# Eight of the first block's table-v rows, four beside the merge and four beside the output projection, taken out of the stage of table u

### What is the reference?

```python
def block(args):
    xb, ib, gb = args                     # 128 rows, their 128 expert numbers and gates
    a = jax.nn.gelu(jnp.einsum('ted,td->te', u[ib], xb), approximate=False)
    return jnp.einsum('te,ted->td', gb * a, v[ib])
...
x = x + merge(b_pool, b_fox, b_mem, gates, w_up_pool, w_up_fox, w_up_mem, w_out)
x = x + peer_ffn(rms_norm(x, norm_ffn_g), w_peer_q, peer_subkeys, peer_u, peer_v)
```

### What was edited?

Two constants grow by four each; the number of jobs left to the stage of table u follows from them.

```diff
-        JOBS_Z, JOBS_M, JOBS_O = 158, 20, 36
+        JOBS_Z, JOBS_M, JOBS_O = 158, 24, 40
```

### Where does the old version spend its time?

How to read it: one execution, slowest core, us unless ns; L and a number is a source line. 1 busy time by engine, 2 the same in 40 slices (tenths; PEclk the granted TensorE clock), 3 DMA queues, 4 the chain that set the end, 5 groups by cost and what they waited for, 6 DMA issues and landing times. The chain is left out here.

```text
span 4019.3 us, 70034 instructions
## 1 busy us (share of the span) xinstructions
PE 3858.8 (96%) x26200; PEld 3682.5 (92%) x26200; DVE 3058.9 (76%) x4100; ACT 1421.3 (35%) x2062; POOL 1526.2 (38%) x1285
## 2 busy tenths in 40 slices
PE   7999999999999896999999999999999999999997
PEld 7999988999999774989899999999999999999997
DVE  6875167777777433878679999999987888888887
ACT  5884122222222222223333333333333333333332
POOL 0000022333323122234215556656566555555551
PEclk9999999999999898999999999999999999999999
DMA  7988888999999897889679889888899999999996
GB/s 268 344 312 299 288 290 329 349 370 377 361 368 372 296 378 278 295 316 353 252 262 335 327 324 331 314 299 306 296 410 334 337 346 345 345 345 340 347 345 255
DMA packets 333939, 1310.11 MB, mean 326 GB/s; under 512 B 46800, under 2 KB 103280, under 8 KB 264192
## 3 DMA queue, kind: packets, MB, share of 16 engines
q1 hardware_dynamic: 201616, 646.09, 43.7%
q0 software_dynamic: 106800, 629.71, 42.6%
q10 hardware_dynamic: 25344, 31.99, 2.2%
HBM read 1237.86 MB, written 69.77 MB: 325 GB/s over the span
## 5 line engine op out<-in xcount | busy, mean ns | idle before, releaser
L130 PE MATMUL acc<-x_hi,w_hi 128*128 128x448 f32 x1296 | 476.7, 368 | 11.6 <-DVE w_lo L119 7.0
L114 ACT ACTIVATE w_hi<-w_raw 128x1024 fp32r<-128x1024 f32 x242 | 256.1, 1060 | 627.2 <-DMA w_raw<-in_w_gate 269.2
L130 PE MATMUL acc<-x_lo,w_hi 128*128 128x448 f32 x1296 | 474.6, 366 | 0.0
L130 PE MATMUL acc<-x_hi,w_lo 128*128 128x448 f32 x1296 | 474.5, 366 | 0.0
L2405 POOL DMA_INDIRECT routes_scratch<-gate_sums,route x320 | 381.0, 1191 | 149.2 <-issue 89.8
L119 DVE TENSOR_TENSOR w_lo<-w_raw,w_hi 128x1024 fp32r<-128x1024 f32 x242 | 295.3, 1222 | 164.2 <-ACT w_hi L114 163.4
L2816 POOL TENSOR_TENSOR tile_full<-act_and_gate 128x320 f32<-128x320 f32 x120 | 318.9, 2657 | 243.1 <-DVE tile_lo L2920 195.8
L2172 ACT ACTIVATE w_hi_a<-w_raw 128x1024 fp32r<-128x1024 f32 x270 | 278.8, 1057 | 290.7 <-PE acc L2990 244.2
L2190 PE MATMUL acc<-h_hi,w_hi_b 128*128 128x320 f32 (+1 forms) x1152 | 367.5, 319 | 14.5 <-DVE w_lo_b L2180 14.5
L2190 PE MATMUL acc<-h_hi,w_hi_a 128*128 128x320 f32 (+1 forms) x1152 | 367.6, 319 | 6.3 <-DVE w_lo_a L2180 5.6
L2190 PE MATMUL acc<-h_lo,w_hi_b 128*128 128x320 f32 (+1 forms) x1152 | 365.9, 318 | 0.0
(11 more groups left out here) (525 smaller groups left out, 10408.9 us busy)
## 6 DMA issues: line engine op xcount, KB each, us to landing
w_raw<-in_w_peer_u SPq DMA_DIRECT2D x256, 512.0 KB, 5.4
w_raw<-in_w_peer_v SPq DMA_DIRECT2D x256, 512.0 KB, 5.7
w_first<-in_w_gate SPq DMA_DIRECT2D x96, 512.0 KB, 4.8
w_raw<-in_w_gate SPq DMA_DIRECT2D x96, 512.0 KB, 7.1
w_first<-in_w_z SPq DMA_DIRECT2D x66, 512.0 KB, 5.2
w_raw<-in_w_z SPq DMA_DIRECT2D x66, 512.0 KB, 7.9
k_ring<-in_cache_k SPq DMA_DIRECT2D x64, 512.0 KB, 7.6
v_ring<-in_cache_v POOLq DMA_DIRECT2D x64, 512.0 KB, 8.6
```

The costliest lines, as they stand in the source:

```text
L114: nc.scalar.activation(w_hi[:, j % 4, :], raw[:, j % 4, :], ACT.Copy).then_inc(q["hi"], 1)
L130: last = nc.tensor.matmul(dst, l_, r_[:, cc, 0:cn], start=(cc == first and p_ == 0), stop=(cc == last_c and p_ == 2))
```

### How fast was the old version?

| | before |
|---|---|
| median of three (lowest to highest) | 4005.16 us (4003.31 to 4030.86) |
| profiled execution: own time, span | 4020.99 us, 4019.3 us |
| TensorE busy over the span | 3858.8 us (96%) |
| VectorE busy | 3058.9 us (76%) |
| ScalarE busy, GpSimd busy | 1421.3 us (35%), 1526.2 us (38%) |
| mean traffic | 326 GB/s |

### What did the forecast say?

The prediction took TensorE to bound the kernel nearly everywhere, gathered rows mattering only where VectorE's late low halves starve it. Its terms, 0 + 3 + 1 - 1 = 3 us, led from 4005 to 4008 us, range 3999 to 4021 us.

### Faster or slower?

New time over old: 1.0023, so close to no change.

The change made the kernel slower by a quarter of a per cent: the ratio of its time to that of the kernel before is 1.0023, with a 95% interval of 1.0014 to 1.0033, which is 9.2 us (5.6 to 13.2) on the 4005.16 us of before. Over 22 executions each the medians are 4022.26 us after and 4010.4 us before, since those of before were timed again beside it.

A forecast was written before the change was run, and what follows sets the result against it.

The forecast's parts named there:

- one term three times too small: Output projection: of at most 15.6 us for four more rows, 3 us were expected to be lost.
- Table u gives nothing back: Table u, stripes 115 to 141: removing eight rows gives back about nothing; 1 us allowed at the change to table v.
- The merge has room: Beside the merge: four more rows fit in VectorE's time and the traffic, 0 to 2 us lost.
- The output projection: Beside the output projection: three buffers already at pace, VectorE falls behind with four more rows; 3 us of at most 15.6.
- The forecast way to clearly slower: Merge and output projection at the ring's pace, 31 us, plus 10 us of lower clock: 4046 us; over 1% slower: 0.03.

### Why the direction was right, and one term three times too small

**The main cause.** The change lost its 9.2 us beside the output projection, because there the rows pass through only three buffers. A buffer is asked for again only when VectorE has used its row, the gather then takes 9.2 us to land, and the row is used for 2.35 us: one row in (9.2 + 2.35) / 3 = 3.9 us. VectorE takes the rows in program order, so each late row holds up the next low half of the weights, and TensorE runs out. The stage, from the last low part of the merged branches to the first matmul of table u, grew as its rows did:

| rows there, buffers | first to last start of a row | the whole stretch |
|---|---|---|
| 36, three (before) | 147.0 us | 180.1 us |
| 40, three (the change) | 157.7 us | 190.0 us |
| 48, three | 181.5 us | 216.4 us |
| 40, four | 142.7 us | 182.7 us |
| 48, four | 160.9 us | 196.0 us |

It was shown by adding a fourth buffer of 8 KB a partition and changing nothing else: the change's 9.2 us (5.6 to 13.2) shrank to 1.2 us (-4.0 to 6.4), and with 48 rows the loss fell from 43 to 19 us. From 1799 to 1945 us VectorE's waits for landing rows went from 25.7 to 3.7 us, and of TensorE's seven waits for a low half, six were gone. The seventh, at the start of the stage, was 9.9 us in place of 4.0: the fourth buffer does not help the first row.

How large the loss must be can be counted only roughly. TensorE needs 10 us for a stripe (103 to 105 of its matmuls and transposes are recorded in 20 us, 52 to a stripe), so the 15 stripes that the rows are spread over last 150 us. In the trace with 48 rows there, 31 rows start in 120.9 us in the middle of the stage, one in 4.03 us; then 150 us have room for 37 rows, the change asks for three too many, 12 us, and 48 rows are 11 too many, 44 us. Over all 48 rows the pace is 181.5 / 47 = 3.86 us, which gives room for 38.9 rows, and 4 and 35 us. The counts span 4 to 12 us and 35 to 44 us; measured were 9.2 and 43 us in time, 9.9 and 36.3 us in the stretch. So the count holds for the order of size, and a closer agreement is luck.

How much of the loss is paid in TensorE's clock was not separated. The mean granted clock of the 22 executions of the change is 0.9825, and that of 31 executions of the kernel before, timed beside the first experiments, 0.9838; the difference, taken of 4010 us, is an estimate of 5 us. With the fourth buffer it was 0.9834, and 0.9835 for the kernel before beside it.

**Table u gives nothing back: right.** The prediction said that none of the eight rows leaves the stretch where VectorE holds up TensorE, since the schedule cuts only behind stripe 115. TensorE had 275 matmuls in 40 us there before and after, and the stage took 1123.1 us in place of 1123.9. VectorE's 3.5 to 6 us less in each 40, and the DMA share's fall from 1.02 to 0.96, came in a part that TensorE already filled.

**The merge has room: right as far as it can be measured.** Four rows more there alone made 2.8 us, with an interval of -1.2 to 6.8 that holds both zero and the 0 to 2 us forecast. In the trace of the whole change VectorE went from 116.4 to 124.2 busy us of 145 and TensorE stayed at 145.0.

**The output projection: the mechanism right, the size wrong.** The prediction saw that three buffers turn over once in 11.6 us, that 36 rows are already at that pace, and that the four more are worth at most 15.6 us. Then it took 3 us of them without a reason from a row. With the four rows moved to this stage alone the kernel was 10.4 us slower (5.6 to 14.8), and the stretch was 9.9 us longer in the trace of the change. The prediction also had VectorE rise to 126 busy us of 140 and the DMA share to near 1.0; they stayed at 115.7 and 0.92, as the ring let no more through, and came to 126.8 and 0.96 only with a fourth buffer. Having found the ring nearly full at 36 rows, it should have charged most of the four at the ring's pace. A little room was left: the 36 rows started one in 4.2 us (147.0 us over 35 steps), the 40 one in 4.04 us, and 10 us were lost, not 15.6. It forecast 4008 us; 9.2 us on the time before are 4014.4 us, inside its range of 3999 to 4021 us, but with a loss three times that of its sum.

**VectorE's own work, or traffic, as the limit: no.** Both were live rivals, since the stage showed VectorE busy 117 of 140 us and a DMA share of 0.92. With 48 rows, twelve of them cut from 2048 to 8 elements took 16.5 us of work from VectorE in 140 us, and its waits for rows grew by 15.5 us; the kernel was 36 us slower than before (26 to 47) in place of 43 (33 to 53). It is the waits that decide here, as the times alone leave room for the 18 us that VectorE's side had forecast. With twelve of the 48 rows not gathered the DMA share fell to 0.82 and the kernel was 39 us slower, which rules out traffic. The same cuts made to four of 40 rows gave 6.0 and 13.6 us, which alone would have decided nothing. VectorE is not far from being the limit all the same: with 48 rows it needs 160 us against TensorE's 150, and with four buffers that fits 10 of the 19 us still lost. The theory held at first after the result, that four instructions of 2.35 us make up the 9.4 us, fits the number by chance: for twelve rows it gave 20 to 28 us, not 43.

**The forecast way to clearly slower did not come.** It had both stages at the ring's pace, 31 us, and the lower clock for another 10 us, 4046 us in all. The merge asks for 24 rows in about 150 us, one in 6 us, far below the ring's pace. The lower clock did show in single executions: with the four rows moved beside the output projection alone, the granted clock was 0.50 to 0.56 for 30 us around the start of table u, and that stage took 1129.3 us in place of 1123.9.

**Repeated gaps as a sign.** The Trainium skill, Perfetto Trace Analysis, Optimization Strategy, says that "consistent bubbles" on the engine that should be saturated can mean too few buffers. The traces agree: TensorE had seven waits for a low half in the stage, behind 19 gaps of VectorE ahead of rows (25.7 us), and a fourth buffer left one wait of TensorE and 5 such gaps with 3.7 us.

By the Trainium skill, DMA: Bandwidth & Descriptors, Anatomy of one DMA, a transfer takes about 2.0 us plus its bytes over 436 GB/s, which for 1 MB gives an estimate of 4.4 us. The trace disagrees for this stage: 9.2 us from issue to landing, with other gathers and the weights under way. By an estimate from the page's figure the ring would have passed one row in (4.4 + 2.35) / 3 = 2.3 us and the change would have been free; the measured landing decides.

### What carries over to other kernels?

A stage that takes jobs through a ring of n buffers can do at most one job per (landing + use) / n, whatever the busy shares say. Before moving jobs into it, count how many fit at that pace into the time of its limiting engine, and charge each one above that at full pace, as an upper bound: neither VectorE at 83% nor a DMA share of 0.92 is room if every buffer is in flight. Take the landing time from a trace of that stage, and look at the first job of the stage by itself. And look where the schedule takes the jobs from: jobs that leave the part of a stage in which TensorE is full give nothing back. If an experiment's effect is the size of the spread, make the suspected cost three times as large before cutting at it.

### What did the runs show of the hardware that was not expected?

A landing gets slower with more gathers under way, but less than the extra buffer wins: with 40 rows and four buffers the median went from 9.2 to 10.0 us, with 48 rows from 8.8 (1799 to 1930 us) to 10.4 us, while the traffic in the window rose from 348 to 381 and 402 GB/s. And the DMA engines had more to give than a share of 0.92 suggested: with four buffers they reached 402 GB/s at a share of 1.00 where they moved 348 at 0.91.

A stage can cost time behind its own end. With 48 rows and four buffers TensorE was busy 14.06 of the 20 us up to 1960 us, at a granted clock of 0.86; from 1960 to 2000 us it was busy 39.26 of 40 us at a granted clock of 0.52, with 136 matmuls recorded where the change with three buffers had 192 at 0.91. That is most of the 15 us by which this execution stood above the median of its run.
